# Projection: last turn of each value block moved, and the norm computed on all columns

## The edit

The last of the three pieces of each value block's turning is moved from right behind the second into the next block's products, behind their first k-tile. The norm's factor is no longer summed into nine columns, finished there and spread through a diagonal matrix: one product of a full matrix of ones with the sums of squares gives every partition the sum of every token, and mean, root, reciprocal and Newton step run on 128x1152.

```diff
--- before.py
+++ after.py
@@ -265,8 +265,7 @@
         w_lo = [w_slot[2], mk.sb("w_lo1", [P, KT, P], F32R)]
         total = tmp[1]
         square = [squares[0], squares[1], tmp[0]]
-        diag = total
-        norm = Rsqrt(mk, "norm", P, TT, D, EPS, [squares[0][:, i * TT:(i + 1) * TT] for i in range(4)])
+        mean, root, guess = squares[0], squares[1], tmp[0]
         x_raw = qo
         acc = [mk.ps(f"acc{s}", [P, NCH, 512]) for s in range(2)]
         small = mk.ps("small", [P, 2, 512])
@@ -282,13 +281,13 @@
         w_hi_done, w_lo_done = mk.sem("w_hi_done"), mk.sem("w_lo_done")
         product = mk.sem("product")
         evacuated = mk.sem("evacuated")
-        sums, diag_done, spread, rms_done = mk.sem("sums"), mk.sem("diag"), mk.sem("spread"), mk.sem("rms_done")
+        spread, mean_done, root_done, rms_done = mk.sem("spread"), mk.sem("mean"), mk.sem("root"), mk.sem("rms_done")
         v_turned, v_copied = mk.sem("v_turned"), mk.sem("v_copied")
         h_done, h_stored = mk.sem("h_done"), mk.sem("h_stored")
 
         first_v = kT[:, 4, :]
         HEAD = 2
-        NORM_AT, SPREAD_AT = 1, 5
+        NORM_AT, LAST_TURN_AT = 1, 1
 
         def acc_runs(r):
             return acc[r][:, :, 0:RUN]
@@ -370,7 +369,8 @@
                 act.activation(square[k % 3], x_raw[:, k, :], ACT.Square).then_inc(squared, 1)
                 if k == 5:
                     high(2)
-            norm.scalar(act)
+            act.wait_ge(mean_done, NCH)
+            act.activation(root, mean, ACT.Sqrt).then_inc(root_done, 1)
             for j in range(2, NB_IN):
                 if j > 2:
                     high(j)
@@ -427,22 +427,15 @@
                 for k in range(half, KT):
                     passes(1, k)
 
-            def sum_squares():
+            def spread_squares():
                 pe.wait_ge(added, KT)
                 pe.wait_ge(consts_in, 16)
-                for t in range(TT):
-                    last = pe.matmul(small[:, 0, t:t + 1], total[:, t * P:(t + 1) * P], ones[:, 0:1],
-                                     start=True, stop=True)
-                last.then_inc(sums, 1)
-
-            def spread_norm():
                 for n in range(NCH):
-                    pe.wait_ge(diag_done, n + 1)
                     if n == 2:
-                        pe.wait_ge(rms_done, 1)
-                    pe.matmul(small[:, n % 2, 0:RUN], ones, run(diag, n), start=True, stop=True).then_inc(spread, 1)
-
-            def multiply(g, r):
+                        pe.wait_ge(mean_done, 1)
+                    pe.matmul(small[:, n % 2, 0:RUN], ones, run(total, n), start=True, stop=True).then_inc(spread, 1)
+
+            def multiply(g, r, turns_last=lambda g: not isinstance(g, int) or 1 <= g <= NKV):
                 if isinstance(g, int) and g == 0:
                     if r == 0:
                         first_blocks()
@@ -452,14 +445,23 @@
                 for k in range(KT):
                     if isinstance(g, int) and g == 1 and r == 0:
                         if k == NORM_AT:
-                            sum_squares()
-                        elif k == SPREAD_AT:
-                            spread_norm()
+                            spread_squares()
+                    if r == 1 and k == LAST_TURN_AT and turns_last(g):
+                        turn(g - 1, 2)
                     for n in range(NCH):
                         last = three_passes(pe, acc[r][:, n, 0:RUN], w_hi[r][:, k, :], w_lo[r][:, k, :],
                                             run(x_hi[:, k, :], n), run(x_lo[:, k, :], n),
                                             start=(k == 0), stop=(k == KT - 1))
                 last.then_inc(product, 1)
+
+            def turn(g, j):
+                t0, n = ((0, 4), (4, 4), (8, 1))[j]
+
+                wait(pe, v_copied, 3 * g + (0, -1, 1)[j])
+                for t in range(n):
+                    last = pe.transpose(small[:, j % 2, t * P:(t + 1) * P],
+                                        tmp[1][:, (t0 + t) * P:(t0 + t + 1) * P], ident)
+                last.then_inc(v_turned, 1)
 
             def turn_v(g, r):
                 if r == 0:
@@ -468,15 +470,13 @@
                     pe.wait_ge(first_scaled, 2)
                 else:
                     pe.wait_ge(evacuated, 2 * g + 2)
-                for j, (t0, n) in enumerate(((0, 4), (4, 4), (8, 1))):
-
-                    wait(pe, v_copied, 3 * g + (0, -1, 1)[j])
-                    for t in range(n):
-                        last = pe.transpose(small[:, j % 2, t * P:(t + 1) * P],
-                                            tmp[1][:, (t0 + t) * P:(t0 + t + 1) * P], ident)
-                    last.then_inc(v_turned, 1)
-
-            pipeline(pe, (0, 1), [(NKV, (multiply, turn_v)), (G_IN, (multiply, None))], 2)
+                for j in range(2):
+                    turn(g, j)
+
+            def multiply_q(g, r):
+                multiply(g, r, turns_last=lambda g: isinstance(g, int) and g == NKV)
+
+            pipeline(pe, (0, 1), [(NKV, (multiply, turn_v)), (G_IN, (multiply_q, None))], 2)
 
         @block.vector
         def _(dve):
@@ -510,18 +510,22 @@
                     dve.tensor_copy(by_runs(kT[:, 0, :]), acc_runs(0)).then_inc(evacuated, 1)
             dve.wait_ge(product, 2)
             dve.tensor_copy(by_runs(first_v), acc_runs(1)).then_inc(evacuated, 1)
-            dve.wait_ge(sums, 1)
-            norm.vector(dve, small[:, 0, 0:TT])
-            for n in range(NCH):
-                tiles = slice(n * TT // NCH, (n + 1) * TT // NCH)
-                dve.tensor_tensor(run(diag, n).rearrange("p (t c) -> p t c", c=P),
-                                  ident[:, None, :].to_broadcast([P, TT // NCH, P]),
-                                  norm.out[:, tiles, None].to_broadcast([P, TT // NCH, P]),
-                                  ALU.mult).then_inc(diag_done, 1)
             for n in range(NCH):
                 dve.wait_ge(spread, n + 1)
-                dve.tensor_copy(run(rms, n), small[:, n % 2, 0:RUN]).then_inc(rms_done, 1)
-            dve.wait_ge(rms_done, NCH)
+                dve.tensor_scalar(run(mean, n), small[:, n % 2, 0:RUN], 1.0 / D, EPS,
+                                  ALU.mult, ALU.add).then_inc(mean_done, 1)
+            dve.wait_ge(root_done, 1)
+            dve.reciprocal(guess, root).then_inc(rms_done, 1)
+            dve.wait_ge(rms_done, 1)
+            dve.scalar_tensor_tensor(out=root, in0=guess, scalar=-0.5, in1=guess,
+                                     op0=ALU.mult, op1=ALU.mult).then_inc(rms_done, 1)
+            dve.wait_ge(rms_done, 2)
+            dve.wait_ge(mean_done, NCH)
+            dve.tensor_tensor(mean, root, mean, ALU.mult).then_inc(rms_done, 1)
+            dve.wait_ge(rms_done, 3)
+            dve.scalar_tensor_tensor(out=rms, in0=mean, scalar=1.5, in1=guess,
+                                     op0=ALU.add, op1=ALU.mult).then_inc(rms_done, 1)
+            dve.wait_ge(rms_done, 4)
 
             dve.wait_ge(evacuated, 2)
             dve.tensor_tensor(kT[:, 0, :], kT[:, 0, :], rms, ALU.mult).then_inc(first_scaled, 1)
```

## The program it belongs to

```python
def rms_norm(x, g, eps=1e-6):
    return x * lax.rsqrt(jnp.mean(x * x, axis=-1, keepdims=True) + eps) * g

# x: 1024 prompt rows and 8 * 16 sample rows of 1024 features
h = rms_norm(x, pre_norm_g)
qa, ka, va, za, qb, kb, vb, zb = jnp.split(h @ w_in, SPLIT_AT, axis=-1)
# then window attention and differential attention, each gated by silu(z),
# x += rms_norm(mix @ w_out, post_g); x += sigmoid(x @ w_gate) * rms_norm(p @ w_ple, ple_g)
# outputs: x, and the new keys and values
```

## Baseline

| what | value |
|---|---|
| time, median of 3 runs | 859.83 us (859.46 to 860.13) |
| profiled execution | 858.4 us, span 856.6 us, mean granted TensorE clock 0.976 |
| busy in the span | PE 795.8 us (93%), DVE 419.1 (49%), ACT 334.3 (39%), POOL 191.5 (22%) |
| PE waiting for ACT's copy (L349) ahead of a turn (L475) | 1.3 us in all, 5 times, longest 0.3 |
| spread of the norm's factor | first matmul (L443) starts at 47.94 us, last copy (L523) starts at 50.41 and ends 0.56 later |
| scaling of the key block 0 (L527), of the value block 0 (L528) | start 51.00 us, 1.36; start 52.28 us, 1.35 |
| ACT's square of 128x1152 (L370) | 1152 ns each |
| block 3 | first matmul starts at 56.42 us |
| PE busy, clock in 256:260 | 2.23 of 4 us, 1.00 |
| in 260:264 | 0.86 of 4 us, 0.91 |
| in 264:268 | 4.00 of 4 us, 0.67 |

### Profiler output for the unedited kernel

The page is one execution under the profiler, slowest core; times in us unless marked ns, Lnnn a source line. Parts: engine busy times, 40 slices in busy tenths (PEclk is TensorE's granted clock), DMA queues, the critical chain, the costliest instruction groups (busy, mean ns, idle before and its releaser), DMA issues. The chain is left out here.

```text
span 856.6 us, 13167 instructions
## 1 busy us (share of the span) xinstructions
PE 795.8 (93%) x5207; PEld 712.8 (83%) x5207; DVE 419.1 (49%) x985; ACT 334.3 (39%) x698; POOL 191.5 (22%) x165
## 2 busy tenths in 40 slices
PE   5999999999987989788789999998999998899998
PEld 5999999999974757655579989997999984598997
DVE  6743221210128889589872222224524248966553
ACT  6421011100006878689773433445322114462011
POOL 0121121221211000044443322223022103812220
PEclk9999999999999999979989999999999999999999
DMA  9032333203002000094027677751730100102201
GB/s 349 32 137 105 131 135 132 105 25 108 0 9 66 2 1 1 9 361 141 1 99 255 233 257 262 262 184 50 261 114 25 50 1 24 49 26 104 105 40 72
DMA packets 36425, 92.58 MB, mean 108 GB/s; under 512 B 4744, under 2 KB 14472, under 8 KB 34184
## 3 DMA queue, kind: packets, MB, share of 16 engines
q1 hardware_dynamic: 33488, 81.69, 26.9%
q10 hardware_dynamic: 2880, 10.11, 3.2%
HBM read 76.13 MB, written 16.58 MB: 108 GB/s over the span
## 5 line engine op out<-in xcount | busy, mean ns | idle before, releaser
L233 PE MATMUL in_acc<-in_x_hi,w_hi 128*128 128x384 f32 x216 | 74.9, 347 | 9.5 <-DVE in_x_lo L490 9.5
L234 PE MATMUL in_acc<-in_x_lo,w_hi 128*128 128x384 f32 x216 | 74.4, 344 | 0.0
L235 PE MATMUL in_acc<-in_x_hi,w_lo 128*128 128x384 f32 x216 | 74.3, 344 | 0.0
L233 PE MATMUL mrg_acc<-mrg_a_hi,w_hi 128*128 128x384 f32 x192 | 66.0, 344 | 8.1 <-DVE mrg_a_lo L1905 3.6
L233 PE MATMUL in_acc<-in_x_hi,in_w_hi 128*128 128x384 f32 x216 | 72.6, 336 | 0.0
L235 PE MATMUL in_acc<-in_x_hi,in_w_lo 128*128 128x384 f32 x216 | 72.2, 334 | 0.0
L234 PE MATMUL in_acc<-in_x_lo,in_w_hi 128*128 128x384 f32 x216 | 72.2, 334 | 0.0
L234 PE MATMUL mrg_acc<-mrg_a_lo,w_hi 128*128 128x384 f32 x192 | 65.4, 341 | 0.0
L235 PE MATMUL mrg_acc<-mrg_a_hi,w_lo 128*128 128x384 f32 x192 | 65.4, 341 | 0.0
L918 ACT ACTIVATE ahead_ring<-ahead_ring,diff_nmax 128x1024 f32<-128x1024 f32 (+7 forms) x64 | 49.0, 769 | 40.5 <-DVE diff_nmax L875 40.1
L233 PE MATMUL mrg_acc<-mrg_a_hi,mrg_w_hi 128*128 128x384 f32 x192 | 64.6, 337 | 0.0
(11 more groups left out here) (255 smaller groups left out, 1962.1 us busy)
## 6 DMA issues: line engine op xcount, KB each, us to landing
ahead_ring<-kb_cache SPq DMA_DIRECT2D x16, 1024.0 KB, 7.2
ahead_ring<-vb_cache SPq DMA_DIRECT2D x16, 1024.0 KB, 8.4
qo<-xT SPq DMA_DIRECT2D x15, 576.0 KB, 7.4
w_raw<-w_in SPq DMA_DIRECT2D x10, 512.0 KB, 3.6
plane<-w_in SPq DMA_DIRECT2D x9, 512.0 KB, 4.3
h_scratch<-qo SPq DMA_DIRECT2D x8, 576.0 KB, 3.8
plane<-h_scratch SPq DMA_DIRECT2D x8, 576.0 KB, 14.7
yT<-mrg_mix SPq DMA_DIRECT2D x7, 576.0 KB, 2.8
```

The lines of the kernel that those rows point to most:

```text
L233: pe.matmul(out, w_hi, x_hi, start=start, stop=False)
L234: pe.matmul(out, w_hi, x_lo, start=False, stop=False)
L235: return pe.matmul(out, w_lo, x_hi, start=False, stop=stop)
```

## Forecast, written ahead of the run

TensorE time was taken to bound the projection until about 250 us. Block 3's later start 4.4, later turns -0.8 and clock 1.2 summed to +4.8 us, giving 864.6 us, range 862.3 to 867.5.

## Measured

The kernel needs nearly the same time, 0.39% more.

The changed kernel took 863.46 us (median of 11 runs, 860.65 to 866.62) against 860.48 us for the kernel before (11 runs, 859.46 to 862.3): ratio 1.0039, 95% interval 1.0024 to 1.0054, so about 3.4 us slower (2.1 to 4.6). The profiled execution of the changed kernel took 860.65 us, its fastest, with a span of 858.8 us and a mean granted clock of 0.967 (0.976 before). A block is one of the 18 groups of 128 weight columns, counted from 0.

What follows compares the result with a forecast made beforehand.

Steps and rivals of the forecast that it cites:

- The reciprocal's price: VectorE's reciprocal in the norm's chain: 6.1 ns a column, so 7.2 us for 1152 columns.
- The chain: From the ones products at 39.6 us to block 3's low weights near 60.8: TensorE starts block 3 4.4 us later.
- the 2 us of removed sums: Nine single-column sums on TensorE, 2.06 us, are removed, but the wait ahead of block 3 swallows the gain.
- The clock: After TensorE idles over 5 us in one piece the clock may fall: 1.2 us more on average.
- The turns: Five waits for the first copy of a turned value block go, 1.3 us in all; later turns give back about 0.8.
- The opposite outcome: Wide reciprocal costs only 1.4 us, block 3 starts 1.3 us earlier, near 857.8 us; faster by over 0.2%: chance 0.07.

## Looking back

### Why the prediction was right, and where a term was off

**The cause.** The kernel became about 3.4 us slower because the reciprocal of the norm's factor now runs on 1152 columns, 7.35 us instead of 0.21, in a chain on which block 3, the fourth group of 128 weight columns, hangs twice: TensorE has to turn the first value block, scaled by that factor, before block 3, and ScalarE waits for the scaled key block before it splits the weights of block 3. Counted from the copy out of block 1, block 3 starts 22.54 us later instead of 18.24. With a copy of 0.76 us in the reciprocal's place it started after 15.98 us and the kernel took 856.2 us. With the reciprocal kept, but block 3's weights split ahead of that wait and the first value block turned inside block 3, the kernel took 853.6 us. The kernel before took 858.7 beside these two (the changed kernel stood at 863.5 against 860.5). So neither the other wide steps nor a busy VectorE make the loss, but what waits for the long reciprocal.

**The reciprocal's price was read rightly.** From 9 columns (213 ns) and 32 (354 ns) the forecast took 6.1 ns a column and 7.2 us for 1152; measured were 7353 ns, 6.25 ns a column from 32 to 1152. Wide products of two tensors on VectorE took 1357 ns. The Trainium skill, VectorE: DVE Perf Modes, section "First, the fixed hardware budget", says that the reciprocal is an iterative divide with a repeat count of 8. The trace fits that in kind, since the reciprocal took 5.4 times the 1357 ns; no run here shows the count. The Trainium skill, VectorE: DVE Perf Modes, section "The TRN2 errata — SBUF-src ops pay a fixed extra latency per instruction", has (N + 151) / 0.96 ns for an fp32 sum of two tensors, which gives an estimate of 1357 ns for 1152 columns; the trace shows 1357 for a product of two.

**The chain was timed rightly.** The forecast followed the chain to the low weights of block 3 and had block 3 start 4.4 us later, with the 2 us of removed sums swallowed by the wait. Measured: 4.30 us later. TensorE was indeed done with block 2 early and waited 4.96 us for the value block, then 0.74 for the low weights. The norm alone, with the turns left in place, gave the same 22.54 us.

**The clock was in the sum, at about its size.** The forecast gave 1.2 us on average for a clock that may fall after over 5 us without work. Measured: block 3 took 14.33 us from its first product to its copy, against 12.99 (68.58 - 55.59) with the moved turns alone and no such idle stretch, 1.34 more. Behind the idle stretch the granted clock was 0.50, the 1.2 GHz level, and eight products in a row started 0.32 us apart; later ones started 0.17 apart. With the idle stretch taken away, by a copy in the reciprocal's place or by freeing block 3 from its waits, the clock read 1.00 from 44 to 76 us. The Trainium skill, TensorE: Matmul & The Clock Gate, section "Wait — 56ns, not 53.3ns?", puts the start-to-start time of back-to-back matmuls at N / 1.2 GHz while the array is cold, which gives an estimate of 0.32 us for 384 columns; the trace agrees, with 0.32.

**The turns were mis-sized.** The forecast gave the moved turns 0.8 us in all, from the waits of 0.25 us that the matmul rows show ahead of them, 1.3 for all five. They gave 2.16 us over the four later ones, about 0.56 each (block 5, with turns ahead of it, took 14.04 us and takes 13.47). With the turns moved alone the stretch from the copy out of block 1 to the last copy was 2.01 us shorter. The time of that kernel, ratio 0.9983 with an interval of 0.9963 to 1.0003, is not clear of no change by itself. The wait on the weight-load rows, 0.49 us, was the better guide: 2.4 us for all five turns, where the matmul rows had 1.3. Matmul rows are 0.34 us long where they start 0.17 apart: a row ends later than the moment when the next may start, and hides part of the gap.

The sum, forecast against measured from the copy out of block 1 to the last copy: 4.4 and 4.30 for the start of block 3; 1.2 and 1.48 for block 3 itself (the clock 1.34, the single turn in it the rest); -0.8 and -2.16 for the later turns; +4.8 and +3.62. The timed difference was 0.39% (0.24 to 0.54%), or 3.4 us, so the forecast of +4.8 lay above its interval. The time forecast was 864.6 us with a range of 862.3 to 867.5, and 863.46 us was measured. That the absolute times lie a little closer than the differences is luck: the forecast was added to 859.83 us, and over 11 runs the kernel before took 860.48.

**The opposite outcome** was to come from a reciprocal that costs what other wide steps do, with 857.8 us, or 2.0 less than the kernel before. With a copy of 0.76 us in its place the kernel was 3.6 us faster than the kernel before (1.9 to 5.3), so this branch was real: whether the change gains or loses lay in one instruction's price per column.

### What to carry to other kernels

Before a calculation is widened from a few columns to all of them, price each operation of its chain per column from two of its shapes in the profile, and follow the last result to who waits for it, through the program order of engines that only do another job in between (here ScalarE's weight split). A long operation on an engine that is half idle was free here once the next block of the limiting engine no longer hung on it: with two waits moved, and the reciprocal left at 7.35 us, the projection took 8.4 us less than with the whole change, and with a cheap operation in the reciprocal's place 7.9 less. For a short gap between matmuls read the weight loads and the starts, not the ends of the matmul rows.

### What the runs showed of the hardware

A VectorE reciprocal took 6.25 ns a column (354 ns for 32 columns, 7353 for 1152), where a product of two tensors of 1152 columns took 1357 ns in all. A single 128x128 fp32 transpose put between the products of a running block cost TensorE 0.11 us (0.46 us between two starts that are 0.35 apart otherwise). And the wait of a single transpose behind eight others, 0.25 us on the matmul rows and 0.49 on the weight-load rows, was worth 0.56 us once removed.
